# Block-diagonal gate products of a gated recurrence: four 64 by 64 quarters of the array in place of two 128 by 128 products

**Trace summary.** How to read it: one execution, slowest core, us unless ns; L and a number is a source line. 1 busy time by engine, 2 the same in 40 slices (tenths; PEclk the granted TensorE clock), 3 DMA queues, 4 the chain that set the end, 5 groups by cost and what they waited for, 6 DMA issues and landing times.

```text
span 1198.4 us, 13942 instructions
## 1 busy us (share of the span) xinstructions
PE 1145.1 (96%) x5682; PEld 555.7 (46%) x5682; DVE 520.2 (43%) x989; ACT 259.7 (22%) x405; POOL 3.3 (0%) x13
## 2 busy tenths in 40 slices
PE   9999999999999999999999989999999999999994
PEld 8999999663333333333333323333333333333331
DVE  6788888882332223333233322322222222222236
ACT  4655655411111111111111111111111111111112
POOL 1000000000000000000000000000000000000000
PEclk9999999999999999999999999999999999999997
DMA  9865844768999999999999999999999999999994
GB/s 229 259 209 173 246 141 129 296 263 325 417 429 427 427 427 428 428 427 428 428 428 427 427 428 428 427 427 428 427 428 427 427 428 428 427 428 428 427 424 157
DMA packets 93276, 443.77 MB, mean 370 GB/s; under 512 B 7848, under 2 KB 65336, under 8 KB 67998
## 3 DMA queue, kind: packets, MB, share of 16 engines
q1 hardware_dynamic: 93038, 442.41, 91.4%
q10 hardware_dynamic: 176, 0.48, 0.1%
HBM read 441.34 MB, written 1.53 MB: 370 GB/s over the span
## 4 chain that ended last, share of the span: by engine, by line
PE 61%; DMA 29%; DVE 6%; ACT 2%; issue 1%; DVEq 0%; SPq 0%; ACTq 0%
DMA ring<-in_w_gu 24%; PE PS L914 21%; PE PS L954 14%; PE PS L705 10%; PE PS L822 6%; DMA ring<-in_w_down 3%; PE PS L844 3%; PE PS L726 2%; DVE w_lo L1060 1%; PE PS L830 1%; DVE tiles L1103 1%; PE PS L837 1%; PE PS L736 1%; PE PS L994 1%; PE PS L877 1%
## 5 line engine op out<-in xcount | busy, mean ns | idle before, releaser
L914 PE MATMUL PS<-ring,mid 128*64 128x512 f32 x1920 | 423.1, 594 | 25.1 <-DMA ring<-in_w_gu 24.6
L914 PEld LDWEIGHTS PS<-ring,mid 128*64 128x64 f32 x1920 | 135.3, 137 | 306.2 <-issue 254.2
L954 PE MATMUL PS<-ring,mid 128*64 128x512 f32 x960 | 213.1, 595 | 0.0
L1382 DVE TENSOR_SCALAR PS<-PS 128x512 f32<-128x512 f32 x30 | 21.0, 699 | 359.0 <-PE PS L914 359.0
L705 PE MATMUL PS<-x_hi,w_hi 128*128 128x320 f32 x448 | 141.2, 315 | 1.4 <-ACT tiles L523 0.6
L705 PE MATMUL PS<-x_lo,w_hi 128*128 128x320 f32 x448 | 139.0, 310 | 0.0
L705 PE MATMUL PS<-x_hi,w_lo 128*128 128x320 f32 x448 | 138.9, 310 | 0.0
L1364 DVE TENSOR_TENSOR ys<-PS,ys 64x512 fp32r<-64x512 f32 x64 | 44.1, 689 | 193.8 <-ACT ys L610 185.6
L954 PEld LDWEIGHTS PS<-ring,mid 128*64 128x64 f32 x960 | 66.1, 137 | 130.2 <-issue 130.0
L1103 DVE SCALAR_TENSOR_TENSOR x_tok<-PS,gate,x_tok 128x1024 f32<-128x1024 f32 (+1 forms) x93 | 115.1, 1276 | 21.0 <-PE PS L844 21.0
L601 ACT ACTIVATE mid<-PS 128x512 f32<-128x512 f32 x30 | 17.9, 597 | 424.7 <-DVE PS L1382 424.7
(11 more groups left out here) (241 smaller groups left out, 751.2 us busy)
## 6 DMA issues: line engine op xcount, KB each, us to landing
ring<-in_w_gu SPq DMA_DIRECT2D x125, 2048.0 KB, 40.3
ring<-in_w_down SPq DMA_DIRECT2D x62, 2048.0 KB, 38.8
raw<-in_w_in SPq DMA_DIRECT2D x56, 512.0 KB, 5.7
ring<-in_w_gu SPq DMA_DIRECT2D x6, 1024.0 KB, 7.9
ring<-in_w_out SPq DMA_DIRECT2D x4, 1024.0 KB, 5.3
ring<-in_w_down SPq DMA_DIRECT2D x4, 1024.0 KB, 41.5
x_tok<-in_x_prompt SPq DMA_DIRECT2D x2, 512.0 KB, 5.0
out<-x SPq DMA_DIRECT2D x2, 512.0 KB, 2.7
```

What stands on the lines that cost most here:

```text
L914: last = mm(PS[64 * a:64 * a + 64, b, :], xgT[:, 2 * (u % 2) + j, u // 2, :], w[:, o:o + HALF], start=False, stop=(u == 3 and j == 1))
L954: last = mm(PS[64 * a:64 * a + 64, XB, :], hT[:, j, u, :], w[:, j * D + a * HALF:j * D + (a + 1) * HALF], start=(u == 0 and j == 0), stop= ...
L1382: dve.tensor_scalar(gm, gm, LIMIT, None, ALU.min).then_inc(gm_ok, 1)
```

**Old kernel.**

- time, median of 3 runs: 1199.38 us (1198.97 to 1200.31)
- span of the profiled execution: 1198.4 us
- TensorE busy (PE): 1145.1 us, 96%
- TensorE weight loads (PEld), beside the products: 555.7 us, 46%
- VectorE (DVE), ScalarE (ACT), GpSimd (POOL) busy: 520.2, 259.7, 3.3 us
- chain that ended last, by engine: PE 61%, DMA 29%, DVE 6%, ACT 2%
- bytes read from HBM: 441.34 MB
- TensorE busy, 157 to 184 us (27 us of the projection stage): 26.90 us
- VectorE and ScalarE busy in the same 27 us: 22.62 and 15.84 us
- DMA rate in that stretch: 137 GB/s
- DMA rate from 300 us to the last 30 us, per slice of 30 us: 417 to 429 GB/s
- granted TensorE clock in all stretches from 20 to 400 us: 1.00

**Task.**

```python
proj = x @ w_in + b_in                     # 1024 -> 7168, seven parts of 1024
xa_c, conv_a_new = causal_dwconv(xa, conv_a_buf, conv_a_w)
# rglru(x = xa_c + conv_a_b, ...)
xb = x.reshape(bsz, s, 16, 64)
r = sigmoid(einsum("bshi,hij->bshj", xb, wa) + ba)
i = sigmoid(einsum("bshi,hij->bshj", xb, wx) + bx)
log_a = -8 * r * softplus(-lam)
a = exp(log_a)
b = sqrt(-expm1(2 * log_a)) * (i * x)
h_t = a_t * h_(t-1) + b_t                  # the recurrence
...
mixed = (sigmoid(m_a) * h * gelu(ga) + sigmoid(m_b) * y_b) @ w_out
x = layernorm(ALPHA * x + mixed)           # then 32 experts, top 4, and a second layernorm
```

**Change tried.** The weights of the gates are stored as 64 columns per gate without zero blocks: partitions 0 to 63 hold the even head of a block, 64 to 127 the odd one. Each block gets four products of 64 rows by 64 columns, each in a quarter of the array of its own. The even head writes both of its gates to bank 6, the odd one to bank 7, with its two gates in swapped halves of the partitions. ScalarE reads them with four activations of 64 partitions instead of two of 128. The zero fill of `wab`, and the wait of its load for that fill, are gone.

```diff
--- before.py
+++ after.py
@@ -137,7 +137,7 @@
         x_tok = place("x_tok", [P, 3, D], XT)
         x1 = place("x1", [P, 3, D], X1)
         y_acc = x_tok
-        wab = x1[:, 0:2, :].rearrange("p a (c n) -> p a c n", c=KC)
+        wab = x1[:, 0, :].rearrange("p (a c n) -> p a c n", a=2, c=KC)
         st_rows = x1[:, 2, :]
 
 
@@ -179,9 +179,9 @@
         PS = ctx.enter_context(nc.psum_tensor("PS", [P, 8, HALF], F32))
 
 
-        tiles = place("tiles", [P, 12 * T + 2 * P], 5 * slot)
+        tiles = place("tiles", [P, 12 * T + P], 5 * slot)
         bgt, cgt, vt, gel, tma, tmb, xc, tr, ti, rr, aa, sq = (tiles[:, i * T:(i + 1) * T] for i in range(12))
-        wcur = tiles[:, 12 * T:12 * T + 2 * P].rearrange("p (a n) -> p a n", a=2)
+        wcur = tiles[:, 12 * T:12 * T + P].rearrange("p (a n) -> p a n", a=2)
         hh = vt
         uc = cgt
         xa_p, xa_s = xa_pad[:, 0:259], xa_pad[:, 259:347].rearrange("p (b s) -> p b s", b=DB)
@@ -362,10 +362,9 @@
             sp.dma_start(st_rows[32:48, :], state_sc[0].rearrange("b j d -> (b j) d")).then_inc(st_in, 16)
             for q in range(2, 5):
                 load_piece(q)
-            sp.wait_ge(zero_ok, 1)
             for a, w in enumerate((lru_wa, lru_wx)):
                 for j in range(2):
-                    sp.dma_start(wab[64 * j:64 * j + 64, a, :, 64 * j:64 * j + 64],
+                    sp.dma_start(wab[64 * j:64 * j + 64, a, :, :],
                                  w[0].rearrange("(c j) i o -> j i c o", j=2)[j]).then_inc(wab_in, 16)
 
             for q in range(5, 7):
@@ -459,7 +458,6 @@
 
             pool.affine_select(out=upper[:, :], in_=upper[:, :], compare_op=ALU.is_gt, fill=0.0,
                                base=0, pattern=[[1, P]], channel_multiplier=-1).then_inc(const_ok, 1)
-            pool.memset(wab, 0.0).then_inc(zero_ok, 1)
             pool.memset(rb[:, NE:], 0.0).then_inc(pad_ok, 1)
             pool.iota(iota, pattern=[[1, ROWS]], base=1, channel_multiplier=0,
                       allow_small_or_imprecise_dtypes=True).then_inc(const_ok, 1)
@@ -523,11 +521,13 @@
                     act.activation(dst, ps, ACT.Tanh, bias=bhalf[:, o:o + 1], scale=0.5).then_inc(proj_taken, 1)
                 if j == 6:
 
-                    act.wait_ge(gates_done, 2 * c + 2)
-                    act.activation(ti, PS[:, 7, 0:T], ACT.Tanh, bias=ghalf[:, KC + c:KC + c + 1], scale=0.5)\
-                       .then_inc(gates_taken, 1)
-                    act.activation(tr, PS[:, 6, 0:T], ACT.Tanh, bias=ghalf[:, c:c + 1], scale=0.5)\
-                       .then_inc(gates_taken, 1)
+                    act.wait_ge(gates_done, c + 1)
+                    for head in range(2):
+                        rows, other = slice(64 * head, 64 * head + 64), slice(64 - 64 * head, 128 - 64 * head)
+                        act.activation(tr[rows, :], PS[rows, 6 + head, 0:T], ACT.Tanh, bias=ghalf[rows, c:c + 1],
+                                       scale=0.5)
+                        act.activation(ti[rows, :], PS[other, 6 + head, 0:T], ACT.Tanh,
+                                       bias=ghalf[rows, KC + c:KC + c + 1], scale=0.5).then_inc(gates_taken, 1)
                     act.wait_ge(gates_taken, 2 * c + 4)
                     act.activation(tr, tr, ACT.Tanh, bias=sp2[:, c:c + 1], scale=sp2[:, c:c + 1]).then_inc(t_ok, 1)
                     act.wait_ge(t_ok, c + 1)
@@ -712,7 +712,11 @@
                     pe.wait_ge(xc_ok, c + 1)
                     pe.wait_ge(gates_taken, 2 * c + 2)
                     for a in range(2):
-                        mm(PS[:, 6 + a, 0:T], wcur[:, a, :], xc, start=True, stop=True).then_inc(gates_done, 1)
+                        for head in range(2):
+                            rows = slice(64 * head, 64 * head + 64)
+                            out = slice(64 * (a ^ head), 64 * (a ^ head) + 64)
+                            last = mm(PS[out, 6 + head, 0:T], wcur[rows, a, :], xc[rows, :], start=True, stop=True)
+                    last.then_inc(gates_done, 1)
 
 
 
@@ -1259,7 +1263,7 @@
                 rows = slice(a * ROWS, (a + 1) * ROWS)
                 dve.tensor_scalar(row_at[rows, :], shift[rows, :], row_no[rows, 0:1], float(1 - a * ROWS),
                                   ALU.add, ALU.add)
-            dve.wait_ge(zero_ok, 2)
+            dve.wait_ge(zero_ok, 1)
             dve.tensor_copy(items[0:1, 0, 0:3], iota[0:1, PREV - 1:PREV + 2])
             dve.wait_ge(x1_ok, 4)
             for q, t in enumerate(T_ORDER):
```

**Predicted.** TensorE and the loop through ScalarE and VectorE were taken to bound the projection stage about equally. About +0.6 us per block over six or seven turns, up to 0.8 us at the last, made +4.6 us: 1204.0 us, range 1200.3 to 1211 us.

**After the run.** The kernel needs nearly the same time, 0.47% more.

The changed kernel is slower. Its median is 1205.11 us (1204.68 to 1205.31) against 1199.20 us (1198.97 to 1200.31) for the kernel before, four runs each; the ratio is 1.0047, with a 95% interval of 1.0034 to 1.0060. A ratio in this text is estimated over the runs and is not exactly the quotient of the two medians. The span of the profiled execution is 1202.9 us, against 1198.4 us.

What follows compares the result with a forecast made beforehand.

Steps and rivals of the forecast that it cites:

- Two limits are equally near: Projection stage: TensorE alone (26.00 us) and the loop through ScalarE and VectorE (26.08 us) bound it about equally, without slack.
- Two more activations: ScalarE's gate reading: four activations per block, not two, starting 0.42 us apart, lengthen the loop by about 0.84 us per block.
- Weight loads of 137 ns, eight in a row: TensorE's gate products: eight 64-column weight loads in a row take 1.10 us, so little of a 0.53 us time is expected.
- halves that run in pairs: TensorE's gate products: if quarters pair up as column halves do, 0.21 us per record, the gates stay near 1.07 us.
- The sum: Projection loop: +0.84 - 0.1 us, a few tenths perhaps regained, about +0.6 us per block, up to 0.8 at the last.
- The strongest way to no slowdown: TensorE's gates: all four quarters overlap, gates fall to 0.53 us, loop grows only 0.2 us per block, time 1201.0 us.
- The delay passes to the end: Expert stage: its weight transfers start when projection slots come free, so the +4.6 us delay reaches the end: 1204.0 us.
- The zero fill and its wait: Gate weight setup: the removed zero fill and its wait lie off the chain; no size was given.

**Why the kernel became slower, and why the prediction of 1204.0 us held.**

The main cause: the new layout makes ScalarE read the gates with four activations of 64 partitions in place of two of 128, an activation of 320 columns takes 0.52 to 0.53 us on 64 partitions as on 128, and ScalarE at that point is on a loop without slack (gate activations, next tanh, split of the next weights, VectorE's recurrence and further splits, TensorE's last piece, next gate products). From the first gate activation to the next tanh it takes 2.18 us instead of 0.98 us. With the split of the activations alone, and the old products, the kernel took 1206.90 us against 1200.09 us; with the quarter products alone, and two activations of full height (which mixes up half of the gate values), it took 1196.34 us.

The account of one block, from the traces: ScalarE +1.20 us, TensorE's gate products 1.09 to 0.74 us, which is -0.35 us, and the halved copy of the weights on VectorE 286 to 218 ns, which is -0.07 us. The sum is +0.78 us, and the measured period went from 26.08 to 26.86 us, +0.78 us. The gate products of the second block began 0.20 us later than before, six periods later those of the last one 4.92 us later (226.61 against 221.69 us), and the output projection behind the last block 5.38 us later. The medians differ by 5.9 us.

- *Two limits are equally near, so a shorter TensorE part gains nothing alone and a longer loop has nowhere to hide.* The loop half was right: adding 0.95 us to ScalarE's stretch added 0.95 us to the period. The other half was too strict. With the quarters and two activations the period fell from 26.08 to 25.66 us and the time by 0.25%, because the gate products are in both limits: they lie on the loop, and they are part of TensorE's own work.
- *Two more activations, 0.42 us each, +0.84 us per block.* The mechanism was right, the term was mis-sized: they cost 1.20 us. The 0.42 us was the distance of two activations of before that read and wrote the same 128 partitions, one starting 0.1 us before the other ended. In the changed kernel each of the four differs from its predecessor in the partitions it reads or in those it writes, and they start 0.54 to 0.55 us apart, after the end of the one before. With four activations ordered so that pairs keep their partitions, the distance was 0.42 us within a pair and 0.54 us between the pairs, which makes 0.95 us of added time instead of 1.20.
- *Weight loads of 137 ns, eight in a row, would hold the gates near 1.1 us, so little comes back on TensorE.* The step that failed: it priced overlapping loads as serial. In four quarters the eight loads took 0.21 us together and the gates 0.74 us, so 0.35 us per block came back. This price was taken from loads on column halves, summed as if one began after the other; loads into different quarters overlap (131 ns each, eight within 0.21 us). The Trainium skill, "TensorEngine Tiling (Array Packing)", section "Key Properties", says that different tiles can load weights and multiply in parallel; the trace agrees. With the products in two quarters only, the loads took 0.73 us and the gates 1.22 us, where 1.07 us was named for halves that run in pairs. The comparison behind that figure, 0.21 us per record against 0.59 us for one, does not by itself say two at a time: records also overlap where each uses the whole array, as the old gate products show, 431 ns long each and four of them in 1.09 us.
- *The sum, +0.6 us per block and 0.8 us at the last.* The two errors are of opposite sign, +0.36 us for the activations and about -0.2 us for TensorE, of which the sum had counted on some 0.15 us, and left the forecast 1.1 us below the measured 1205.11 us. The direction and the path of the delay were understood; that the number came so near is in part luck, since the errors cancel in part. The period grew by 0.78 us, the last block added 0.46 us (5.38 less 4.92) where up to 0.8 us was named.
- *The strongest way to no slowdown, all four quarters at once.* The quarters did overlap nearly like that (0.74 us, where 0.53 us was named), and it was not enough, since the activations cost more than they were thought to.
- *The delay passes to the end through the stream of expert weights.* Borne out by the traces: the changed kernel is 5.38 us late at the output projection and 5.4 us at the experts' products that begin at 302.01 us before and at 307.43 us now. It stays 5.4 us late up to the first long wait for weights (from 653.44 us before), which is 0.9 us shorter in the changed kernel (40.85 against 41.73 us); behind it the changed kernel is 4.5 us late (709.62 against 705.14 us), and so it is at the end of the profiled span. The medians differ by 5.9 us; the profiled execution of the changed kernel was its fastest of four. What shortens that wait was not tried.
- *The zero fill and its wait are off the chain.* Nothing speaks against it: with small weights, no fill and the gates on the diagonal, the time was that of the kernel before (1200.16 against 1200.09 us).

The Trainium skill, "TensorEngine Tiling (Array Packing)", section "PSUM Bottleneck", warns that tiling speeds up TensorE and not the emptying of PSUM. This kernel is a case of it, with the loss in the number of reading instructions: 0.35 us per block gained on TensorE, 1.20 us lost on the engine that reads the banks.

**What to carry to other kernels.**

When products are packed into parts of the array, count the instructions that read the results before counting the products: if the packed outputs lie in other banks or partition halves than the reader wants, each extra reading instruction costs its full columns, whatever its height (here 0.42 to 0.55 us for 320 columns of 64 partitions). Two limits that differ by 0.1 us should be told apart all the same: find which instructions lie in both, because these are the ones whose shortening pays (here the gate products, 0.4 us per block) while what is added to the longer one is paid in full (here 0.95 us of 0.95 us). A term taken from the distance of two instructions holds only for the same pattern of operands.

**What the runs showed of the hardware.**

- Four 64 by 64 quarters of the array ran together: eight records of 320 columns in 0.70 to 0.74 us, against 1.22 us in two quarters and 1.09 us for four records of full size. Eight weight loads of 64 by 64 took 0.21 us when spread over four quarters and 0.73 us over two.
- Two activations in a row overlap by about 0.1 us (start to start 0.42 us at a length of 0.53 us) when they read and write the same partitions, of 64 as of 128. The overlap is gone (0.54 to 0.55 us) when either the partitions read or the partitions written change. Reading the same PSUM bank twice is not the reason: in the kernel before, L513 and L514 read one bank on 128 partitions (columns of the prompt, then of the samples), and the second starts at 149.22 us, 0.11 us before the first, of 0.46 us from 148.87 us, ends. The Trainium skill, "ScalarE: Activation LUTs", section "What ACT_TABLE_LOAD costs", gives about 93 ns of overlap for activations back to back; the first case agrees, the second does not.
